# The end of a router, rearranged: modulation products earlier, rounded tokens in the other half of the gate memory, a subtraction in eight pieces, the last masks folded

### What does this kernel compute?

```python
def peer(h, wq, keys, u, v):
    q = (x @ wq).reshape(t, PEER_HEADS, 2, PEER_HALF)          # 8 heads, two halves of 128
    sc = jnp.einsum('thpc,hpnc->thpn', q, keys)                # 128 scores for each half
    s_top, i_top = lax.top_k(sc, PEER_TOPK)                    # 16 best of each half
    cand = s_top[:, :, 0, :, None] + s_top[:, :, 1, None, :]   # 256 sums
    cs, ci = lax.top_k(cand.reshape(...), PEER_TOPK)           # 16 best experts of a head
    idx = i1 * PEER_N_KEYS + i2
    g = jax.nn.softmax(cs, axis=-1)
    a = jnp.einsum('thkd,td->thk', u[idx], x)                  # in blocks of tokens
    act = jax.nn.gelu(a, approximate=False) * g
    return jnp.einsum('thk,thkd->td', act, v[idx])
```

### What does the change do?

Five edits, all at the routers' end or for it. First, the products' places in the list: in layer 0 one after each of the units 3 to 8 (before: 4 to 8) and the last two behind the list; in layer 1 after the units 5 and 7 (before: in unit 9). Second, the token step `htok` moves from the list's end to the fifth place of unit 9, behind the last gates. Third, `hh`, `hl` and `htok` change places in memory with `uraw` and `vraw`; so `hh` waits for the first half's last store and the expert loads for the second half's. Fourth, `hl` is written in eight instructions of 384 numbers for a partition instead of one of 3072. Fifth, the last masks are folded by additions, and the warm matmuls, now three, wait for `hl` and the row numbers.

```diff
@@ -209,11 +209,13 @@
                     o.append(("store", L, g // NSLOT, g // (NSLOT // 2) % 2))
             if 0 <= q - AHEAD < ALL_SLOTS:
                 o.append(("rest", L, q - AHEAD))
-            if L == 0 and 4 <= u < UNITS - 1 and r == PER_UNIT - 1 or u == UNITS - 1 and r % 2:
+            if u == UNITS - 1 and r == 4:
+                o.append(("htok", L))
+            if FIRST_HOT <= u < UNITS - 1 and r == PER_UNIT - 1 and (L == 0 or u % 2 and u > FIRST_HOT):
                 o += next_ada()
     while len(done) < len(late):
         o += next_ada()
-    return o + [("adat",) + late[-1][1:], ("htok", L)]
+    return o + [("adat",) + late[-1][1:]]
 
 
 def build(nc, ins, outs):
@@ -365,11 +367,11 @@
                 win2 = sb("win2", [P, 2, 2, PW], where=pl)
                 adap = sb("adap", [P, len(ADA_POOL) - 1, K * CH], where=pl)
             with ExitStack() as dn:
-                uraw = sb("uraw", [P, 2, 2 * D], where=dn)
-                vraw = sb("vraw", [P, 2, 2 * D], where=dn)
                 hh = sb("hh", [P, K, TD], F32R, where=dn)
                 hl = sb("hl", [P, K, TD], F32R, where=dn)
                 htok = sb("htok", [P, GT, D], where=dn)
+                uraw = sb("uraw", [P, 2, 2 * D], where=dn)
+                vraw = sb("vraw", [P, 2, 2 * D], where=dn)
                 uh = sb("uh", [P, 2, D], F32R, where=dn)
                 ul = sb("ul", [P, 2, D], F32R, where=dn)
                 vh = sb("vh", [P, 2, D], F32R, where=dn)
@@ -583,12 +585,12 @@
                             sp.wait_ge(wm_ready, q + (2 + 4))
                             load_gates(g * GROUP + (2 * p + 6), p // 2)
 
-                sp.wait_ge(stored[0], 16 * ((L + 1) * DT + 1))
+                sp.wait_ge(stored[1], 16 * ((L + 1) * DT + 1))
                 for p in range(2):
                     load_u(L, p, p)
                 for p in range(2):
                     load_v(L, p, p)
-                sp.wait_ge(stored[1], 16 * ((L + 1) * DT + 1))
+                sp.wait_ge(stored[0], 16 * ((L + 1) * DT + 1))
                 sp.wait_ge(r_full, R_END[L])
                 load_gates(0, 0)
                 load_gates(4, 1)
@@ -736,8 +738,9 @@
                         if 0 <= g < ALL_SLOTS:
                             high_part(g)
                 pool.wait_ge(split_h, L + 1)
-                pool.tensor_tensor(hl[:, :, :], hT[:, :, 0:TD], hh[:, :, :].bitcast(F32), ALU.subtract
-                                   ).then_inc(h_split, 1)
+                for k in range(K):
+                    last = pool.tensor_tensor(hl[:, k, :], hT[:, k, 0:TD], hh[:, k, :].bitcast(F32), ALU.subtract)
+                last.then_inc(h_split, 1)
                 pool.wait_ge(h_split, L + 1)
                 pool.wait_ge(htok_full, (L + 1) * GT)
                 pool.wait_ge(r_full, R_END[L])
@@ -832,7 +835,7 @@
                         act.copy(mod[:, name[1], j // 2, 4 * (j % 2):4 * (j % 2) + 4, :],
                                  ring[L][n % 2][:, 0:8].rearrange("p (m c) -> p m c", c=2)).then_inc(r_free, 1)
                     elif kind == "htok":
-                        act.wait_ge(stored[1], 16 * ((L + 1) * DT + 1))
+                        act.wait_ge(stored[0], 16 * ((L + 1) * DT + 1))
                         act.copy(hh[:, :, :], hT[:, :, 0:TD]).then_inc(split_h, 1)
                         for j in range(GT):
                             act.wait_ge(htok_full, L * GT + j + 1)
@@ -1457,8 +1460,12 @@
                 last.then_inc(mask_scaled, 1)
                 v.wait_ge(mask_scaled, (L + 1) * UNITS)
                 t = TILES - 1
+                m3 = mask[:, :, :, :, :].rearrange("p c t a k -> p (c t) (a k)")
+                for n in (8 * TOPK, 4 * TOPK, 2 * TOPK):
+                    then(v.tensor_tensor(m3[:, :, 0:n], m3[:, :, 0:n], m3[:, :, n:2 * n], ALU.add))
                 for c in range(2):
-                    last = v.tensor_reduce(heads(i12[:, t % 2, c, HALF * TOPK:PH * TOPK]), mask[:, c, :, :, :].rearrange("p t a k -> p t k a"), AX.X, ALU.add)
+                    last = v.tensor_tensor(heads(i12[:, t % 2, c, HALF * TOPK:PH * TOPK]), mask[:, c, :, 0, :],
+                                           mask[:, c, :, 1, :], ALU.add)
                 last.then_inc(mask_done, 1)
                 row_numbers(t)
                 normalise(t)
@@ -1733,8 +1740,9 @@
                         spread(q, c % 2, first and c == 0, last and c == GROUP - 1)
 
                 pe.wait_ge(htok_ready, (L + 1) * GT)
-                keep_warm(5)
                 pe.wait_ge(h_split, L + 1)
+                pe.wait_ge(idx_ready, (L + 1) * GT)
+                keep_warm(3)
                 pe.wait_ge(split_h, L + 1)
                 pe.wait_ge(a_free, BEFORE[L])
                 pe.wait_ge(r_free, R_END[L])
```

### What does the profiler show before the change?

One profiled execution on the slowest core, in us unless ns is written; L12 is line 12 of the kernel. 1 busy time (PEld: TensorE's weight loads), 2 busy tenths in 40 slices (PEclk: granted clock), 3 DMA queues, 4 the chain that ended last, 5 costly groups with the idle time before them and its releaser, 6 DMA issues.

```text
span 3167.9 us, 48593 instructions
## 1 busy us (share of the span) xinstructions
PE 3001.9 (95%) x15946; PEld 2501.8 (79%) x15946; DVE 2797.2 (88%) x5568; ACT 1210.3 (38%) x2077; POOL 1892.7 (60%) x1387
## 2 busy tenths in 40 slices
PE   7998987889999999999999898789999999999998
PEld 6856654479999999999997455579999999999997
DVE  3474597989999999999998689989999999999998
ACT  3332355633333333333333347633333333333333
POOL 1000166767677887776663058767777776777663
PEclk9999999999999999999999899999999999999999
DMA  5231366799999999999997446789999999999995
GB/s 238 72 133 49 136 237 266 295 378 409 408 407 409 403 407 385 410 409 401 409 398 269 185 171 266 304 333 406 409 410 399 409 401 387 409 395 410 408 402 223
DMA packets 248698, 1049.33 MB, mean 331 GB/s; under 512 B 23056, under 2 KB 72976, under 8 KB 205840
## 3 DMA queue, kind: packets, MB, share of 16 engines
q0 software_dynamic: 147456, 536.94, 43.0%
q1 hardware_dynamic: 99408, 460.72, 37.4%
q10 hardware_dynamic: 1728, 50.33, 3.7%
HBM read 994.68 MB, written 53.22 MB: 331 GB/s over the span
## 4 chain that ended last, share of the span: by engine, by line
PE 83%; DVE 11%; DMA 3%; issue 1%; ACT 1%; POOL 1%; DVEq 0%; SPq 0%; ACTq 0%
PE bankA L1713 11%; PE bankA L1711 11%; PE bankA L1712 11%; PE bankD L1724 7%; PE bankD L1725 7%; PE bankD L1723 7%; PE bankA L1671 4%; PE bankA L1725 4%; PE bankA L1724 4%; PE bankA L1723 4%; DVE hot L1420 2%; DMA wch<-in_wq 2%; PE bankD L1912 1%; PE bankD L1926 1%; PE bankA L1775 1%
## 5 line engine op out<-in xcount | busy, mean ns | idle before, releaser
L1711 PE MATMUL bankA<-hh,uh 128*128 128x384 f32 x2048 | 687.1, 335 | 1.7 <-DVE ul L1471 1.7
L1713 PE MATMUL bankA<-hh,ul 128*128 128x384 f32 x2048 | 687.4, 336 | 0.0
L1712 PE MATMUL bankA<-hl,uh 128*128 128x384 f32 x2048 | 685.9, 335 | 0.0
L709 POOL DMA_INDIRECT hT<-in_u,idxc x320 | 449.6, 1405 | 171.6 <-issue 76.1
L709 POOL DMA_INDIRECT hT<-in_v,idxc x320 | 440.7, 1377 | 182.2 <-issue 67.1
L857 ACT ACTIVATE wt<-bankA 128x384 f32<-128x384 f32 x256 | 126.0, 492 | 1046.3 <-PE bankA L1713 808.3
L1487 DVE SCALAR_TENSOR_TENSOR wch<-hT,a,wch 128x1024 f32<-128x1024 f32 x320 | 399.3, 1278 | 7.0 <-DMA hT<-in_v,idxc 5.2
L1724 PE MATMUL bankD<-vl,wh 128*128 128x512 f32 x1024 | 399.8, 390 | 0.0
L1725 PE MATMUL bankD<-vh,wl 128*128 128x512 f32 x1024 | 399.3, 390 | 0.0
L1723 PE MATMUL bankD<-vh,wh 128*128 128x512 f32 x1024 | 398.3, 389 | 0.0
L1478 DVE CUSTOM_DVE_ANT_0 hT<-hT,htok 128x1024 f32<-128x1024 f32 x320 | 383.1, 1221 | 15.6 <-DMA hT<-in_u,idxc 9.7
(11 more groups left out here) (255 smaller groups left out, 5618.5 us busy)
## 6 DMA issues: line engine op xcount, KB each, us to landing
uraw<-in_uT SPq DMA_DIRECT2D x128, 1024.0 KB
vraw<-in_vP SPq DMA_DIRECT2D x128, 1024.0 KB
wch<-in_wq SPq DMA_DIRECT2D x34, 2048.0 KB, 8.4
gates_scratch<-gbuf ACTq DMA_DIRECT2D x12, 4096.0 KB, 14.1
wch<-gates_scratch SPq DMA_DIRECT2D x64, 768.0 KB
wch<-in_ada SPq DMA_DIRECT2D x19, 2048.0 KB, 8.7
wch<-in_qkv SPq DMA_DIRECT2D x3, 2048.0 KB, 23.6
adap<-in_ada SPq DMA_DIRECT2D x3, 2048.0 KB, 15.8
```

Source lines behind the costliest of these rows:

```text
L709: pool.indirect_dma_start(out=row_buf[slot], out_offset=None, in_=table.rearrange("l e d -> (l e) d"), in_offset=bass.IndirectOffsetOnAxis ...
L1711: pe.matmul(abank[c], hi, hh[:, k, :], start=k == 0, stop=False)
L1712: pe.matmul(abank[c], hi, hl[:, k, :], start=False, stop=False)
L1713: last = pe.matmul(abank[c], lo, hh[:, k, :], start=False, stop=k == K - 1)
```

### How long did it take before?

| what | value |
|---|---|
| median of three runs | 3171.96 us (3168.54 to 3177.21) |
| profiled execution, its own time | 3170.31 us |
| its span, first to last instruction | 3167.9 us |
| TensorE busy | 3001.9 us, 95% |
| VectorE busy | 2797.2 us, 88% |
| GpSimd busy | 1892.7 us, 60% |
| ScalarE busy | 1210.3 us, 38% |
| mean of one `uh` rounding (ScalarE) and one `ul` (VectorE) | 1.05 and 1.23 us |
| last store of gates to `hh`, layer 0 | 629.55 to 647.87 us |

### Did it help?

Run time stayed within half a per cent, up by 0.37%.

The changed kernel took 3183.68 us (median of 9 runs, 3178.08 to 3190.76) where the kernel before took 3171.75 in the same comparison (9 runs): ratio 1.0037, 95% interval 1.0026 to 1.0048. It is slower by 12 us; 3182 was predicted. The sum came out, but not all of its terms: one is half of what it should be, and a stage that no step spoke of hid part of that.

A forecast was written before the change was run, and what follows sets the result against it. With the dense stage's length fixed by TensorE, the routers' ends and VectorE's waits for TensorE count: +18.0 for reloads, -7.65 at the ends, +10.4 in total, giving 3182 us on the median; range 3168 to 3192.

The forecast's parts named there:

- The reloads: Both layers' searches: products delay chunk loads, so VectorE waits at `hot`, about 36 us in layer 0, 11 in layer 1.
- The term of 18.0: Added waits at `hot` in both layers from moved products: 5.4 + 1.4 + 11.2 = +18.0 us; bounds 11 to 28.5.
- the new wait of layer 0: Layer 0, product after unit 3: the next projection chunk's reload makes VectorE wait 5.4 us.
- the displaced old one: Layer 0's first old wait, 5.9 us, now behind another wait; the others' mean is 7.7; 1.4 us added.
- Rival 3: Searches: TensorE's lead covers the new reloads, only the ends count; 3164 us, 3160 without stops; chance 0.06.
- The stops of `hl`: Last search of each layer: GpSimd's eight `hl` pieces stop VectorE, taken as 2.0 us a layer.
- the high end: Upper bound of `hl`'s stops in each last search: one piece at the cast, three in the mask chain, 3.9 us.
- Rival 2: Last search of each layer: all of `hl`, 7.1 us, stops VectorE in place of 2.0; 3192 us; chance 0.12.
- The ends: Routers' ends, last mask products to first dense matmul: 11.25 us with stops; gains 7.55 in layer 0, 0.1 in layer 1.
- The five additions: Mask folding at the routers' end: two reductions, 3.9 us in layer 0, become five additions of 1.85 us (1.4 to 2.6).
- the expert loads: Routers' ends: expert loads wait for the last store, landing about 644 and 2071, before TensorE asks; costed at nothing.
- all on the path: Routers' ends: three warm matmuls, after row numbers and `hl`, put their whole 4.6 us ahead of the first dense matmul.

The follow-up runs named there:

- experiment 1: Changed kernel with its modulation products put back late (layer 0 at their old places, none in layer 1's searches): 3166.84 us, ratio 0.9988.
- experiment 4: Changed kernel with only three `hl` pieces on GpSimd, begun behind VectorE's last cast, and five on VectorE: 3181.07 us.
- experiment 7: Changed kernel with `hl` in one GpSimd instruction at the changed kernel's place: 3189.44 us, ratio 1.0056.
- experiment 6: Changed kernel with a product unit's second chunk used up two places earlier and gate stores, except the last, four places later: 3164.39 us, ratio 0.9982.
- experiment 5: Changed kernel with the gate stores, except the last, issued four places later in ScalarE's list: 3211.37 us, ratio 1.0127.
- experiment 12: Changed kernel without the three pairs of warm matmuls ahead of each dense stage: 3180.17 us.
- experiment 8: Changed kernel with second chunks used up earlier, gate stores four places later, and `hl` split between GpSimd and VectorE: 3165.29 us, ratio 0.9977.
- experiment 10: Changed kernel with `hl` split; layer 0 with earlier-used second chunks and late stores; layer 1 without products in its searches: 3160.63 us, ratio 0.9965.
- experiment 9: Changed kernel with second chunks used up earlier and 256 KB stores during searches instead of 4 MB; only waits read, time not compared.
- experiment 3: Changed kernel with the second chunk of each unit with a product used up two places earlier: 3176.28 us, ratio 1.0015.

### Why was the prediction right in the sum, and where it was wrong?

**The reloads: right in cause, place and nearly in size.** Five waits in layer 0 and two in layer 1 were forecast, at about 36 and 11 us; they were 36.9 and 12.9 (33.7 to 36.9 and 10.1 to 11.1 in four other kernels with the same places). The term of 18.0 measured 20.8 by the waits, 20.4 by the routers of experiment 1, and 16.8 by its medians. Within it the new wait of layer 0 was 4.8 us (5.4 forecast) and those of layer 1 7.4 and 5.5 (5.6 each), but the displaced old one grew from 5.9 to 9.1, by 3.2 where 1.4 was added. Rival 3, that TensorE's lead covers them, is out. What I had not seen is that the old waits have a second cause, the store: I read a store's 14.1 us and a load's 8.0 from the rows and never laid them beside each other in time. In the kernel before, the loads ahead of the four waits landed after 7.9, 10.8, 11.9 and 10.6 us; only the first, from which the 8.0 was taken, ran beside the last 3 us of a store and no more. In the changed kernel that one runs beside a store too.

**The stops of `hl`: the term that was mis-sized.** I took 2.0 us for each layer, with bounds of 0.7 and 3.9. It was 4.3, over the high end: row numbers 0.3, four candidate sums 3.2, cast 0.8. The step that failed is "one piece at the cast, three in the mask chain" for a high end: it names no candidate sums. Each of the four sums found a piece under way and waited it out; experiment 4 takes the pieces away and has 0.63 us, experiment 7 moves the whole stop to one instruction. The high end's own picture came in experiment 6, layer 0: the cast and three of the mask chain, 3.2 us. From the row numbers to the last mask products it is 6.6 us without pieces, 10.9 in the changed kernel, 9.9 there and 10.7 in experiment 5's layer 0. So the place where the pieces begin decides which instructions stop; the sum stays between 3.3 and 4.3 us. Rival 2, all 7.1 us, did not come either: the pieces after the cast ran beside instructions that read one tensor, and `hl` had ended before the mask chain.

**The ends: right.** 9.25 us were forecast from the mask products to the first dense matmul (without the stops); 8.81 and 9.21 were measured. The five additions took 1.84 us (1.85 forecast). `hh` started right behind the last store's issue (633.37 after 632.99), and the expert loads cost nothing, though the first landed at 650.1 and 2078.1 where 644 and 2071 were worked out: the searches ended later too. That the warm matmuls are "all on the path" is only half true: without them the first dense matmul waits for `ul` and comes 2.0 and 2.3 us earlier, not 4.6, as experiment 12 shows.

**The sum.** By these terms the routers had to lose 20.8 + 8.6 - 12.1 = 17.3 us; they lost 17.5 (2.3 and 15.2), where I had 10.4. The profiled pair differs by only 13.9 us, since its middle stage was 4.4 us shorter; the medians differ by 12. That I said 3182 and got 3184 is therefore partly luck: the loss in the routers was underestimated by 7 us, and in the profiled pair a stage that nobody changed gave back 4.4. Why the middle differs is open. It goes with the granted clock, and no run ties it to an edit.

### What carries over to other kernels?

- A load that "waits for its buffer" can also be waiting for bytes: lay the other transfers beside it in time before the buffer's place is moved. Moving only one of two causes gave 7 us of an expected 50.
- When work is moved to an engine that shares a port, look at what the other engine does in that very stretch, instruction by instruction: a run of short two-input instructions can pay one piece each, as the four sums did here.
- When a router gets shorter, ask what the next stage must have by then. Here the first gates are loaded behind the last store, and with late stores layer 0's dense stage was 2.0 to 9.6 us longer (experiments 5, 6, 8 and 10).

### What had not been expected of the hardware

- Four additions of 64 elements in a row, 0.63 us alone, took 3.87 us beside a chain of 0.96 us GpSimd pieces, in both layers. In layer 0 of experiment 6, where VectorE's row numbers began at 625.79 and GpSimd's first piece at 625.83, they took 0.63 us, and the eight pieces 8.83 us instead of 7.71, the first of them 1.68: there it was GpSimd that waited first. VectorE was stopped all the same, a little later, by 3.2 us at the cast and in the mask chain.
- A 2 MB load landed after 8.1 us without a 4 MB store beside it, and after 12.4 to 15.9 with one, which itself took 18.7 to 19.9 (medians of two loads, 455 to 482 us, in experiment 9, the changed kernel and experiments 3 and 5).
- The middle stage, the same code in all kernels, took 147.1 to 153.5 us, with a mean granted clock of 0.93 in the changed kernel (147.9 us) and 0.90 in the kernel before (152.2 us).
